# Three groups of three tiles instead of a front of four and one group of five, in a transformer layer with a 16,384-expert mixture

### What is the reference?

```python
h = rmsnorm(x, norm1) * (1 + sc1) + sh1
qkv_a, z_a, a_a, b_a, q_b, k_b, v_b = split(h @ w_in)       # 3592 columns
o_a = gdn_mixer(qkv_a, z_a, a_a, b_a, conv_buf, s0)         # causal conv, gated delta rule, 4 heads
o_b = diff_attn(q_b, k_b, v_b)                              # two softmaxes, block-causal, 4 heads
x = x + g1 * (concat(o_a, o_b) @ w_out)
h2 = rmsnorm(x, norm2) * (1 + sc2) + sh2
# peer(h2), for each token: 8 heads, the best 16 of 16384 experts a head
qh = (h2 @ w_q)                                             # 2048 columns
s1, i1 = top_k(scores of 128 keys, 16); s2, i2 = top_k(scores of 128 keys, 16)
top_s, pos = top_k(s1 + s2, 16); eidx = i1 * 128 + i2; gate = softmax(top_s)
u, v = peer_u[eidx], peer_v[eidx]                           # 128 rows of 1024 each, a token
y = sum over k of gate * gelu(u . h2) * v
x = x + g2 * y;  out = rmsnorm(x, final_norm)
```

### Which lines change?

The front handles tiles 0 to 2. Tiles 3 to 5 and tiles 6 to 8 are each taken from projection to routing while the stream runs, as two groups in turn, each group with its own stages. The weights of the input projection and of the output projection are loaded for each group. The first group hands the convolution's last rows and the DeltaNet state to the second through memory, as the front does to the first. A group without the sample tile projects 384 columns of tokens, in one PSUM bank; the other projects 288, also in one bank, where the five tiles took 544 in two. In the projection stages three slots in four leave their weighted sum to VectorE, in DeltaNet one in four, in attention one in three, as before, at the places of the new stages. Some places within the projection and attention stages are moved by a slot or so.

```diff
 NSLOT = PH * TOPK
-FRONT = 4
+FRONT = 3
 LAST = FRONT - 1
...
-HELD = FRONT
+HELD = 4
 LAG = 3
 BEHIND = 2
 ROUTE_FROM, ROUTE_STEP, ROUTE_LONG = 4, 30.5, 52.5
-PROJECT_AT, DELTA_AT, ATTEND_AT, ROUTE_AT = 115, 221, 334, 477
-EVERY = ((PROJECT_AT, DELTA_AT, 4, (0, 1, 2)), (DELTA_AT, ATTEND_AT, 4, (0,)), (ATTEND_AT, NSLOT * FRONT, 3, (0,)))
+
+
+@dataclass
+class Group:
+    t0: int
+    t1: int
+    stage: int
+    project_at: float
+    steps: tuple
+    delta_at: float
+    apart: float
+    attend_at: float
+    base: float
+    step: float
+    behind: float
+    pace: float
+    route_at: float
+    routes: list
+
+
+FIRST = Group(3, 6, 2, 88, (2.6, 2.2), 167, 14.4, 251, 16, 4.0, 8.9, 0.6, 338, [(3, 338, 384), (4, 365, 413), (5, 394, 442)])
+LATER = Group(6, 9, 3, 443, (2.5, 2.0), 522, 14.4, 606, 18, 5.4, 9.2, 0.6, 724, [(6, 727, 768), (7, 772, 896), (8, 900, 1024)])
+SECOND = LATER.t0
+EVERY = tuple(x for y in (FIRST, LATER) for x in ((y.project_at, y.delta_at, 4, (0, 1, 2)), (y.delta_at, y.attend_at, 4, (0,)), (y.attend_at, y.route_at, 3, (0,))))
...
-        self.g, self.d, self.pace = g, d, pace
+    def __init__(self, nc, g, d, m, t0, t1, wout, V, base, step, behind, pace=1.0):
+        self.g, self.d, self.pace, self.behind = g, d, pace, behind
...
-        return self.at(n, off - 5.8) + 3 * self.step
+        return self.at(n, off) + self.behind
...
-    return t >= FRONT or number(t + 1, 0) <= PROJECT_AT
+    return t >= SECOND or number(t + 1, 0) <= FIRST.project_at
...
-    return FRONT <= t < NT
+    return SECOND <= t < NT
...
-    def __init__(self, nc, g, d, m, t0, base, steps, kept):
-        self.g, self.d, self.t0, self.n = g, d, t0, NTILES - t0
-        n = self.n
+
+    def __init__(self, nc, g, d, m, t0, t1, base, steps, kept):
+        self.g, self.d, self.t0, self.t1, self.n = g, d, t0, t1, t1 - t0
+        n, self.sampled = self.n, int(t1 > NT)
+        self.full, self.kinds = n - self.sampled, 1 + self.sampled
+        self.TAPS = self.kinds * (CONV_W - 1) * 12
         self.rows, self.z, self.ab = kept
         self.units = [(b // 4, b) for b in range(self.BLOCKS)] + [(self.ZED, i) for i in range(n)]
-        self.units += [(self.SAMPLE, c) for c in range(3)] + [(self.TAIL, 0)] + [(c, i) for c in (5, 6, 7) for i in range(n)]
+        self.units += [(self.SAMPLE, c) for c in range(3 * self.sampled)] + [(self.TAIL, 0)] + [(c, i) for c in (5, 6, 7) for i in range(n)]
...
         self.base, self.steps = base, steps
-        self.long = (n - 1) * P
-        self.cols = self.long + LS
-        self.half = self.cols // 2
-        self.wide = self.cols + 2 * (CONV_W - 1)
+        self.long = self.full * P
+        self.cols = self.long + LS * self.sampled
+        self.halves = 1 if self.cols <= 512 else 2
+        self.half = self.cols // self.halves
+        self.wide = self.cols + self.kinds * (CONV_W - 1)
         self.xt = self.rows[:, :, :, :, :].rearrange("p t j h c -> p t (j h c)")[:, :, 0:D]
...
-            for j, name in enumerate(("new_conv_p", "new_conv_s")):
-                sp.dma_start(d[name][0, 0].rearrange("j (b c) -> (j b) c", c=P), self.ends[j * half:(j + 1) * half, :]).then_inc(s["out_stored"], 16)
+            if self.sampled:
+                to = [d[name][0, 0] for name in ("new_conv_p", "new_conv_s")]
+            else:
+                to = [g["pre"][self.t1 * P:self.t1 * P + 3, :]]
+            for j, rows in enumerate(to):
+                sp.dma_start(rows.rearrange("j (b c) -> (j b) c", c=P), self.ends[j * half:(j + 1) * half, :]).then_inc(s["out_stored"], 16)
 
...
-                        for x, b in enumerate(self.YB[k % 2]):
+                        for x, b in enumerate(self.YB[k % 2][0:self.halves]):
                             last = pe.matmul(PS[:, b, 0:half], self.w[:, order % 2, j, i % 4 * P:(i % 4 + 1) * P], self.hT[:, j, x * half:(x + 1) * half],
                                              start=(j == 0), stop=(j == DC - 1))
...
         sp.wait_ge(s["s_ready"], n)
-        sp.dma_start(d["new_gdn_p"][0, 0].rearrange("h k v -> k h v"), self.S[:, 0, :, :]).then_inc(s["out_done"], 16)
-        sp.dma_start(d["new_gdn_s"][0, 0].rearrange("h k v -> k h v"), self.S[:, 1, :, :]).then_inc(s["out_done"], 16)
+        if self.sampled:
+            sp.dma_start(d["new_gdn_p"][0, 0].rearrange("h k v -> k h v"), self.S[:, 0, :, :]).then_inc(s["out_done"], 16)
+            sp.dma_start(d["new_gdn_s"][0, 0].rearrange("h k v -> k h v"), self.S[:, 1, :, :]).then_inc(s["out_done"], 16)
+        else:
+            sp.dma_start(g["state"].rearrange("p (h c) -> p h c", h=H), self.S[:, 0, :, :]).then_inc(s["out_done"], 16)
...
 
         stage(0, lambda m: Router(nc, g, d, m, 1, [(t, ROUTE_FROM + ROUTE_STEP * (t - 1), ROUTE_FROM + ROUTE_STEP * (t - 1) + ROUTE_LONG) for t in range(1, FRONT)]))
-        with ExitStack() as both:
-            late = Apart(nc, both, m)
-            kept = (late.sb("rows_kept", [P, NTILES - FRONT, 3, H, P]), late.sb("z_kept", [P, NTILES - FRONT, H, P]), late.sb("ab_kept", [P, NTILES - FRONT, 8]))
-            stage(PROJECT_AT, lambda m: Projection(nc, g, d, m, FRONT, 15, (3.3, 2.0), kept))
-            stage(DELTA_AT, lambda m: Delta(nc, g, d, m, FRONT, 14, 14.4, kept))
-        stage(ATTEND_AT, lambda m: Attention(nc, g, d, m, FRONT, NTILES, None, None, 16, 4.7, 0.66))
-        steady = range(FRONT, NTILES)
-        stage(0, lambda m: Router(nc, g, d, m, 2, [(t, max(ROUTE_AT + 5, number(t - 1, 4)), number(t, 0)) for t in steady]))
+
+        def group_of(x):
+            n = x.t1 - x.t0
+            with ExitStack() as both:
+                late = Apart(nc, both, m)
+                kept = (late.sb("rows_kept", [P, n, 3, H, P]), late.sb("z_kept", [P, n, H, P]), late.sb("ab_kept", [P, n, 8]))
+                stage(x.project_at, lambda m: Projection(nc, g, d, m, x.t0, x.t1, 15, x.steps, kept))
+                stage(x.delta_at, lambda m: Delta(nc, g, d, m, x.t0, x.t1, 14, x.apart, kept))
+            stage(x.attend_at, lambda m: Attention(nc, g, d, m, x.t0, x.t1, None, None, x.base, x.step, x.behind, x.pace))
+            stage(0, lambda m: Router(nc, g, d, m, x.stage, x.routes))
+
+        for x in (FIRST, LATER):
+            group_of(x)
         e.router = stages[-1][1]
         for _, s, _ in stages:
             s.experts = e
...
```

More of the change, by code:

```diff
@@ L3 @@
 from contextlib import ExitStack
+from dataclasses import dataclass
 import numpy as np
@@ L440, in _ @@
             load_x(act, 1)
[L441 to L445, removed]
+            if LAST > 2:
+                with act.Fori(0, LAST - 2) as t:
+                    normalise(t + 1)
+                    load_x(act, t + 2)
+                    evacuate(t)
+                    finish_conv(t)
             normalise(LAST - 1)
@@ L2295, in __init__ @@
         self.cT = m.sb("cT2", [P, 2, self.long])
-        self.cS = m.sb("cS2", [P, self.BLOCKS, LS])
-        self.tails = m.sb("tails", [P, 2, CONV_W - 1, 12])
+        self.tails = m.sb("tails", [P, self.kinds, CONV_W - 1, 12])
         self.ends = self.small[0:self.TAPS, :]
[L2299 to L2303, removed]
+        self.ss = m.sb("ssp", [P, 2, self.full])
+        self.rs = m.sb("rsp", [P, 2, self.full])
+        if self.sampled:
+            self.cS = m.sb("cS2", [P, self.BLOCKS, LS])
+            self.sqs = self.acc[0:LS, :, 0:H * P].rearrange("p c (h x) -> p c h x", h=H) if self.wide > H * P else m.sb("sqs", [LS, 2, H, P])
+            self.sss = m.sb("sss", [LS, 2, H])
+            self.rss = m.sb("rss", [LS, 2, H])
         names = ("zeroed small_in taps_psum taps_sb normal hT_psum hT_sb y_psum y_sb tapped sum silu t_psum squares mean root rstd normed v_rows "
@@ L2340, in streams @@
             sp.dma_start(self.small[0:half, :], g["pre"][t0 * P:t0 * P + 3, :].rearrange("j (b c) -> (j b) c", c=P)).then_inc(s["small_in"], 16)
-            sp.dma_start(self.small[half:2 * half, :], d["state_conv"][0, 0].rearrange("j (b c) -> (j b) c", c=P)).then_inc(s["small_in"], 16)
-            sp.dma_start(self.small[2 * half:, :], d["conv_w"][0].rearrange("j (b c) -> (j b) c", c=P)).then_inc(s["small_in"], 16)
-            for i in range(n - 1):
+            if self.sampled:
+                sp.dma_start(self.small[half:2 * half, :], d["state_conv"][0, 0].rearrange("j (b c) -> (j b) c", c=P)).then_inc(s["small_in"], 16)
+            sp.dma_start(self.small[self.TAPS:, :], d["conv_w"][0].rearrange("j (b c) -> (j b) c", c=P)).then_inc(s["small_in"], 16)
+            for i in range(self.full):
                 sp.dma_start(self.xt[:, i, :], d["x_prompt"][0, (t0 + i) * P:(t0 + i + 1) * P, :]).then_inc(self.x_in[i], 16)
             weights(0)
-            sp.wait_ge(s["zeroed"], 1)
-            sp.dma_start(self.xt[0:LS, n - 1, :], d["x_sample"][0]).then_inc(self.x_in[n - 1], 16)
+            if self.sampled:
+                sp.wait_ge(s["zeroed"], 1)
+                sp.dma_start(self.xt[0:LS, n - 1, :], d["x_sample"][0]).then_inc(self.x_in[n - 1], 16)
```

(49 more changed lines are left out.)

43 lines of the change are left out of this document (23 added, 20 removed).

### What did one profiled run look like?

The page is one execution under the profiler, slowest core; times in us unless marked ns, Lnnn a source line. Parts: engine busy times, 40 slices in busy tenths (PEclk is TensorE's granted clock), DMA queues, the critical chain, the costliest instruction groups (busy, mean ns, idle before and its releaser), DMA issues.

```text
span 4061.6 us, 37439 instructions
## 1 busy us (share of the span) xinstructions
PE 3220.1 (79%) x11159; PEld 1726.6 (43%) x11159; DVE 2525.4 (62%) x5289; ACT 1581.0 (39%) x4437; POOL 1190.2 (29%) x1161
## 2 busy tenths in 40 slices
PE   7989686788769887985677777588779779779876
PEld 2437453455346434662333444244235235225322
DVE  1327346398869557885666565846756855765664
ACT  2223241333337324543565542243343343343333
POOL 0013000333433223333322232233433433333342
PEclk9999798799979898997898888799999999999998
DMA  9232331998999789889876779699999999999997
GB/s 343 104 138 102 135 140 60 400 333 314 350 350 388 300 339 364 297 309 360 333 281 244 279 295 377 259 408 411 421 399 410 421 395 422 411 417 416 405 387 318
DMA packets 235072, 1303.38 MB, mean 321 GB/s; under 512 B 25861, under 2 KB 30237, under 8 KB 98682
## 3 DMA queue, kind: packets, MB, share of 16 engines
q0 software_dynamic: 156016, 1120.64, 69.6%
q1 hardware_dynamic: 75146, 170.27, 11.3%
q10 hardware_dynamic: 3712, 10.09, 0.7%
HBM read 1270.18 MB, written 35.05 MB: 321 GB/s over the span
## 4 chain that ended last, share of the span: by engine, by line
PE 34%; DMA 24%; DVE 12%; ACT 6%; issue 4%; SPq 1%; POOL 1%; DVEq 0%; ACTq 0%; POOLq 0%
DMA uvbuf<-in_peer_uv,idx 20%; PE PS L2173 18%; DVE uvbuf L2206 5%; PE PS L1820 4%; PE PS L2529 3%; PE PS L1495 2%; DMA uvbuf<-in_peer_uv,idx_s 1%; PE PS L1431 1%; PE PS L2526 1%; DMA wq<-in_peer_wq 1%; DVE yacc L2192 1%; PE PS L1467 1%; ACT sc L1327 1%; DMA ckeys<-rest_scratch 1%; PE PS L1806 1%
## 5 line engine op out<-in xcount | busy, mean ns | idle before, releaser
L2173 PE MATMUL PS<-uvbuf,diag 128*128 128x512 f32 x3620 | 1775.8, 626 | 347.3 <-ACT diag L2127 290.6
L2050 POOL DMA_INDIRECT uvbuf<-in_peer_uv,idx x1024 | 1084.5, 1059 | 2125.1 <-PE PS L2173 1893.1
L2173 PEld LDWEIGHTS PS<-uvbuf,diag 128*128 128x128 f32 x3620 | 670.7, 199 | 1201.9 <-ACT diag L2127 610.3
L2206 DVE SCALAR_TENSOR_TENSOR uvbuf<-uvbuf,PS 128x1024 f32<-128x1024 f32 x544 | 663.7, 1220 | 521.3 <-DMA uvbuf<-in_peer_uv,idx 464.1
L2206 DVE SCALAR_TENSOR_TENSOR uvbuf<-uvbuf,h2e 128x1024 f32<-128x1024 f32 x512 | 621.1, 1220 | 309.5 <-DMA uvbuf<-in_peer_uv,idx 308.0
L2120 ACT ACTIVATE dots<-dots 128x1 f32<-128x1 f32 x1056 | 213.3, 202 | 1482.6 <-DVE uvbuf L2206 1480.0
L2127 ACT ACTIVATE diag<-ident,dots 128x128 f32<-128x128 f32 x905 | 363.4, 402 | 94.1 <-PE PS L2173 66.0
L1820 PEld LDWEIGHTS PS<-h2T,wq 128*128 128x128 f32 x2304 | 292.2, 193 | 118.0 <-issue 105.3
L2122 ACT ACTIVATE dots<-dots,gate 128x1 f32<-128x1 f32 x1024 | 301.2, 294 | 33.3
L1820 PE MATMUL PS<-h2T,wq 128*128 128x128 f32 x2304 | 296.0, 277 | 20.2 <-ACT qhT L1765 7.4
L482 PE MATMUL PS<-w_in_sb,hT 128*128 128x512 f32 (+1 forms) x512 | 203.1, 556 | 3.7 <-DVE hT L507 2.7
(11 more groups left out here) (444 smaller groups left out, 3280.4 us busy)
## 6 DMA issues: line engine op xcount, KB each, us to landing
wq<-in_peer_wq SPq DMA_DIRECT2D x12, 2048.0 KB, 37.1
uvbuf<-in_peer_uv,idx POOLq DMA_INDIRECT x1024, 10.3
w_in_sb<-in_w_in SPq DMA_DIRECT2D x7, 2048.0 KB, 19.9
wst<-in_w_in SPq DMA_DIRECT2D x7, 2048.0 KB, 24.2
wada<-in_w_ada SPq DMA_DIRECT2D x5, 2048.0 KB, 15.2
wq<-in_w_ada SPq DMA_DIRECT2D x5, 2048.0 KB, 9.2
sh<-pre_scratch SPq DMA_DIRECT2D x12, 768.0 KB, 5.7
wout<-in_w_out SPq DMA_DIRECT2D x2, 4096.0 KB, 24.7
```

Source lines behind the costliest of these rows:

```text
L2050: pool.indirect_dma_start(out=g["uvbuf"][:, c % RING, :], out_offset=None, in_=d["peer_uv"], in_offset=bass.IndirectOffsetOnAxis(ap=at, ax ...
L2173: last = pe.matmul(PS[:, h, :], g["diag"][:, (at - 1) % DIAGS, :], g["uvbuf"][:, c % RING, D + h * 512:D + (h + 1) * 512], start=(n == 0), ...
L2206: dve.scalar_tensor_tensor(g["uvbuf"][:, c % RING, 0:D], g["uvbuf"][:, c % RING, 0:D], 1.0, h2, ALU.mult, ALU.mult, accum_out=g["dots"][:, ...
```

### What were the times without the change?

| | before |
|---|---|
| time, median of 3 runs | 4065.59 us (4060.08 to 4077.52) |
| the profiled execution: time | 4063.33 us |
| the profiled execution: span | 4061.6 us |
| TensorE matmul busy | 3220.1 us (79%) |
| VectorE busy | 2525.4 us (62%) |
| ScalarE busy | 1581.0 us (39%) |
| moved by DMA | 1303.38 MB, mean 321 GB/s |
| of these the software queue (the gathers) | 1120.64 MB |
| mean granted TensorE clock | 0.913 of full speed |

### Did it help?

Slower: a run takes 1.4% more time than it did.

The changed kernel took 4123.78 us (median of 4 runs, 4121.14 to 4126.67) against 4067.62 us of the kernel before in the same comparison (4060.08 to 4077.52): ratio 1.014, 95% interval 1.0123 to 1.0157. I had forecast 3975 us.

The account below looks back on a forecast made before the run. Outside the slots with little woven in, the engines and their order, not DMA, were taken to bound the kernel. 4065 us less 120 for the front plus 30 in the stream gave 3975 us, range 3915 to 4045.

Parts of the forecast that it names:

- The front's sum: Before the first gather: one tile less saves 51 us of projection, 25 of DeltaNet and 45 of attention, about 120 us.
- the price of the stream: In the woven stages: losses priced by stage rise from 555 to 585 us, 30 more.
- all routing: In the stream: routing loses 75 us plus 35 for tile 4 before, 145 after, since tiles 3 to 6 are routed close together.
- tile 4's hasty routing: In the stream of the kernel before: routing tile 4 in haste loses 35 us.
- 14 MB of weights read twice: In the projection stages: part of the 110 us loss forecast after the change, in 158 slots.
- the largest single miss: Attention in the stream: loss falls from 235 us in 143 slots to 180 in 205, because these are thinner woven.
- The way that I had named as the strongest one to slower: Woven slots keep their cost; some 200 more at 1 us each eat the 120: 4145 us; slower had chance 0.10.

### Why was the prediction wrong?

**The front's sum was right, its terms less so.** The forecast took 120 us off for one tile less ahead of the first gather, all of it on the path. Measured: the first slot starts 115 us earlier. The projection's matmuls fell by 50.6 us (forecast 51). Up to DeltaNet's last result the front is 86 us shorter (449.1 to 363.3 us) where 76 were forecast; attention and what follows up to the first slot gave 29 where 45 were forecast, because the rest of tile 0's routing then stood alone for 28 us longer. That these two misses nearly cancel is luck.

**The step that failed is the price of the stream.** The loss of a stage is here its time less 2.5 us for each of its slots. The forecast gave the woven stages 30 us more loss in all (555 to 585); they lost 193 us more (612 to 805), and the slots that follow with little woven in 22 less. The main cause of the slowdown is the split into two groups. With the split alone, four tiles still in the front, the kernel took 4180.39 us against 4060.50 (ratio 1.0299, 1.0277 to 1.0322): 120 us lost, 110 between the two spans. Moving tile 3 from the front into the first group on top of that does pay: 52 us between the spans, 115 saved less 62 in the stream (64 us by the ratios of the two kernels to the kernel before). So the part of the change that I argued from was right by itself, and the split that came with it cost twice what it brought. One group of six tiles, without a split, was not tried, nor were other places for the two groups.

**Where the split loses.** With the split alone, the stages' losses rise by 57 us in routing (about half), 26 in projection, 18 in attention and 9 in DeltaNet. In the kernel before tiles 5 to 8 were routed in 124 slots each at 2.6 us a slot, 11 or 12 us over the pace of 2.5 for a prompt tile and 20 for the sample tile. In the changed kernel the second group has to follow, so tiles 3 to 5 are routed within 105 slots and tile 6 in 41: 3.6 to 3.7 us a slot, 40 to 54 us over for the same work. The forecast gave all routing 35 us more; with the whole change it was 79, less 22 back. It had tile 4's hasty routing in the kernel before at 35 us, where it lost 67. Another 26 us are projection. Its columns of q, k and v for DeltaNet are twelve blocks a group whether it has five tiles or two, and the only cost of a second group that the forecast named here was 14 MB of weights read twice; with 35 MB of weights not loaded the changed kernel gained 9 us. A block costs the stream 3.3 us with 544 columns of tokens (slots 130 to 170, 40 us over) and 2.4 with 256 or 288 (28 and 29 us over in 31 and 30 slots): half the columns take under a third off. The row at 1600 us that I had read as projection lies in DeltaNet's stage (1494 to 1885 us).

**Attention was the largest single miss.** I had it fall by 55 us, from 235 to 180, because its work would be spread over 205 slots instead of 143. It rose by 47 (224 to 271). With the split alone the same 20 heads as before were spread over 189 slots instead of 143 and lost 242 us instead of 224. A head costs 10.5 to 12.3 us over 2.5 a slot in all three kernels, at 4.0, 4.7 or 5.4 slots a head, and there are 24 heads woven now instead of 20. My argument was that TensorE, busy 72% there, had room and thinner weaving would use it. Thinner weaving lowered nothing. Part of the rise comes with each group: the first 16 slots of an attention stage, before its first head is under way, lost 22 us before, and 16 and 21 us in the two groups after. The chain there runs through the loads of the cached keys (28.1 us before, 22.4 and 29.7 after).

**What a woven slot waits for.** Four runs of the changed kernel, each with one resource relieved, kept most of the loss. With 35 MB of weights not loaded it took 4114.81 us (9 less); with half of the matmuls in projection and routing 4058.93 (65 less, though the granted clock of the first projection stage fell from 0.88 to 0.79 with it); with half of every dot product, 553 us of VectorE's busy time, 4045.10 (79 less); with gathers of half the bytes 3818.73, of which 138 us fall in slots with little woven in and at the end, and 157 in the 764 woven ones, 0.21 us each. (The changed kernel had been timed on another chip; by the ratios to the kernel before these gains are 3 to 7 us smaller.) The clearest stretch is slots 275 to 315, in the first attention stage: 190.0 us, 90 over, of the stage's 126. It took 190.3 us without the weights, 190.9 with half of every dot product and 189.8 with half the bytes, and 192.5 with half of the matmuls in projection and routing, which leaves attention's own alone. The changed kernel first, then the one with half the bytes:

```profile
core 0: us, PE busy (x) PEld busy (x) DVE busy (x) ACT busy (x) POOL busy (x), PEclk, DMA share, GB/s
1529.10:1719.20 190.10, 132.24 (x401) 71.34 (x400) 119.84 (x202) 127.33 (x264) 43.07 (x40) 0.83 0.63 235
...
1463.70:1653.50 189.80, 134.08 (x405) 72.39 (x404) 119.79 (x202) 127.24 (x264) 44.98 (x41) 0.84 0.39 123
```

So in these slots neither transfers nor the dot products set the pace, and no engine is busy over 71% of the time. What stays is waiting from engine to engine. In the first attention stage of the changed kernel (343 us), the waits by length, VectorE's and the gathers' (us in total, times, longest):

```profile
engine line waited for: us in total, times, longest us
DVE uvbuf L2230 <- DMA uvbuf<-in_peer_uv,idx: 46.2, 18, 9.7
DVE yat L1625 <- PE PS L1519: 25.7, 6, 6.3
DVE inv L1583 <- ACT sc L1351: 24.7, 8, 4.9
DVE obs L1605 <- ACT yat L1376: 15.4, 3, 8.0
DVE qz L1302 <- SPq L3116: 14.3, 1, 14.3
```

```profile
POOL uvbuf L2074 <- PE PS L2197: 229.6, 51, 16.7
```

Of the waits shown VectorE stands 80 us for attention's own results and the stage's entry (25.7 + 24.7 + 15.4 + 14.3), and 46 for gathers, which themselves wait 230 us until TensorE's weighted sums free a buffer. A stretch of it, in the timeline of that stage (start, duration, engine, line; in brackets the idle time before and what ended it):

```profile
1557.74 1.28 ACT L2144 ACT_TABLE_LOAD   x1
...
1559.59 1.28 ACT L1351 ACT_TABLE_LOAD   x1
1560.88 0.72 ACT L1351 ACTIVATE sc<-sc,mx 128x512 f32<-128x512 f32 x1
1561.51 0.19 ACT L1351 ACTIVATION_READ_ACCUMULATOR sc<-sc,mx 128x1 f32 x1
1561.71 1.28 ACT L2144 ACT_TABLE_LOAD   x1
1561.73 0.17 DVE L1583 RECIPROCAL inv<-ls 128x2 f32<-128x2 f32 x1 [4.48 <-ACT sc L1351]
...
1563.77 1.22 DVE L2230 SCALAR_TENSOR_TENSOR uvbuf<-uvbuf,h2e 128x1024 f32<-128x1024 f32 x1
...
1563.90 2.50 PE L1455 MATMUL PS<-KT,qz 128*128 128x512 f32 x4 [4.19 <-DVE sc L1567]
...
1569.28 2.60 PE L2197 MATMUL PS<-uvbuf,diag 128*128 128x512 f32 x4
...
1572.16 1.06 POOL L2074 DMA_INDIRECT uvbuf<-in_peer_uv,idx  x1 [11.23 <-PE PS L2197]
```

A softmax's row sums on ScalarE end VectorE's wait of 4.48 us, VectorE's scores end TensorE's of 4.19, and the slots' dot products and weighted sums stand behind them in the same programs; the next gather then waits 11.23 us for a buffer. The Trainium skill, "PSUM — Partial Sum Buffer", section "Engine vs sequencer instructions", has the queues of ScalarE and VectorE strictly first in, first out, and TensorE's matmuls in program order; nothing in this timeline speaks against it.

Part of these hand-overs is a cost that I had not counted. Between the slots' Gelu (L2144) and the softmax's Exp (L1351) the trace has an `ACT_TABLE_LOAD` of 1.28 us on ScalarE, one each way, and two of them lie in the 4.48 us that VectorE waits above. In the 40 slots from 275 to 315 there are 46, 59 us of ScalarE's time; in the chain of work that ended last, L1351 and L2144 without a tile are such loads:

```profile
L2144 ACT ACT_TABLE_LOAD x23 | 29.5, 1283 | 0.3
L1351 ACT ACT_TABLE_LOAD x21 | 26.9, 1283 | 0.4
```

```profile
by line: PE PS L1519 13.0%; issue 12.3%; PE PS L1455 10.8%; PE PS L2197 10.3%; ACT L1351 8.1%; PE PS L1491 7.5%; ACT sc L1351 7.5%; ACT L2144 7.4%; DVE mx L1573 2.5%; PE PS L1476 2.5%; DVE sc L1562 2.4%; ACT dots L2146 1.6%; ACT L1381 1.4%;
```

The attention stages have 70 table loads before, 86 with the split alone and 104 after, with losses of 224, 242 and 271 us; on the chain they stand for 46 us before and 63 after, so for 17 of the 47 us more at most. That is 3.5 a head before and 4.3 in both kernels that have the split.

That these hand-overs are the loss is read from the waits, the chain and what the four runs left over. No run removed them or the table loads by themselves, so how the price of a piece divides among its waits stays open. Nor was it tried what it costs that VectorE takes 200 of the weighted sums now instead of 147.

**The way that I had named as the strongest one to slower** (every woven slot keeps its cost, whatever is put in it; some 200 more of them at 1 us each; 4145 us) was the near one: the mean loss of a woven slot went from 1.20 us (612 in 508) to 1.05 (805 in 764). There are 256 more woven slots and not 200, at a price that fell a little; that 193 us more loss came out near the 200 is luck in part. I had given slower as a whole one chance in ten.

### What carries over to other kernels?

In these three kernels woven work was best priced by the piece (loss of a stage over the undisturbed pace, divided by the blocks, heads or tiles in it), times the pieces that the new schedule has; don't spread a fixed amount of engine work over more slots. A split of a group pays its per-group pieces again and takes from the work after it the room in which it was nearly free. And before a change is bought for shortening a front, look at what is split for it: between the spans the move gained 52 us here and the split lost 110. Where an engine alternates between woven work and the stream, count its changes of function too.

### What did the runs show of the hardware that I had not expected?

A DMA share of 0.93 at 361 GB/s was no limit: with 35 MB fewer the share of that stage fell to 0.87 and its time stayed (280.3 and 280.6 us). Where DMA did bound the slots, the share was 1.00 at 411 GB/s, and half the bytes took the slot from 2.63 to 2.17 us, not to half: the share there was 0.78 then, so DMA no longer held them. In this case the rate beside the best rate of the same trace told more than the share. The Trainium skill, "Perfetto Trace Analysis", section "Identifying the Most-Contended Engine", calls the occupancy of 16 DMA engines misleading and asks for HBM utilization instead; these runs agree, with the numbers above. By the packet records of the two kernels a gather's 8 KB packet also takes longer in the woven stages, 333 to 349 ns on average, stage by stage, against 318; why was not tried.

A table load of ScalarE took 1.28 us each time in all traces here. With Gelu of the slots and Exp of the softmax woven into each other, 46 of them took 59 us of a stretch of 190.
